# A hybrid decoder layer on 8 cores: the order of keys, values and the delta rule's inversion is changed

**Profile.** How to read it: one execution, slowest core, us unless ns; L and a number is a source line. 1 busy time by engine, 2 the same in 40 slices (tenths; PEclk the granted TensorE clock), 3 DMA queues, 4 the chain that set the end, 5 groups by cost and what they waited for, 6 DMA issues and landing times.

```text
span 367.4 us, 6667 instructions; the slowest of 8 cores (359.9 to 367.4 us)
## 1 busy us (share of the span) xinstructions
PE 317.7 (86%) x2879; PEld 169.7 (46%) x2879; DVE 159.9 (44%) x377; ACT 101.6 (28%) x196; POOL 57.3 (16%) x79
## 2 busy tenths in 40 slices
PE   0698998997999965989899999989999999986664
PEld 0277887734575423445465454325754333321111
DVE  0675999994368152768756542103230101100002
ACT  2653540347123303209131134223221212100001
POOL 0655261050000088830000000000000000000000
PEclk9999999998999989688999999999999999999998
DMA  5999983089997999463699999999999999999992
GB/s 94 314 332 241 323 321 122 0 263 322 319 353 244 313 339 346 186 209 141 232 264 337 326 318 331 351 349 343 339 352 340 348 303 331 339 350 346 352 332 87
DMA packets 16302, 105.19 MB, mean 286 GB/s; under 512 B 1936, under 2 KB 2448, under 8 KB 4240
## 3 DMA queue, kind: packets, MB, share of 16 engines
q1 hardware_dynamic: 14976, 101.39, 82.3%
q10 hardware_dynamic: 1296, 3.36, 3.0%
HBM read 104.48 MB, written 0.26 MB: 285 GB/s over the span
## 4 chain that ended last, share of the span: by engine, by line
PE 59%; DMA 20%; DVE 10%; issue 5%; ACT 2%; SPq 2%; ACTq 0%; DVEq 0%
PE ps L360 24%; DMA late_ring<-wall 9%; DMA buf<-wall 8%; PE ps L475 4%; DMA ring<-wall 3%; DVE buf L1207 3%; PE ps L353 3%; PE ps L664 3%; PE ps L653 2%; PE ps L483 2%; PE ps L515 2%; PE ps L807 2%; PE ps L781 2%; PE ps L829 2%; SPq L302 2%
## 5 line engine op out<-in xcount | busy, mean ns | idle before, releaser
L360 PE MATMUL ps<-ring,h_last 128*64 128x512 f32 x136 | 41.4, 697 | 2.5 <-issue 2.5
L403 PE MATMUL ps<-x_hi,w_hi 128*128 128x512 f32 x64 | 27.3, 426 | 11.0 <-ACT x_hi L922 11.0
L406 PE MATMUL ps<-x_lo,w_hi 128*128 128x512 f32 x64 | 27.4, 428 | 1.5 <-DVE x_lo L1181 1.4
L1498 DVE TENSOR_TENSOR resid<-resid,ps 128x256 f32<-128x256 f32 x6 | 2.3, 418 | 56.0 <-PE ps L360 56.0
L1207 DVE SCALAR_TENSOR_TENSOR buf<-buf,cols 128x509 f32<-128x509 f32 (+2 forms) x24 | 26.2, 1093 | 0.9
L360 PE MATMUL ps<-ring,lhs 128*64 128x512 f32 x104 | 24.1, 597 | 0.4 <-DVE lhs L1505 0.4
L889 POOL TENSOR_TENSOR w_lo<-ring,w_hi 128x1024 fp32r<-128x1024 f32 x8 | 19.6, 2452 | 30.9 <-ACT w_hi L922 30.9
L912 POOL TENSOR_TENSOR tap_tmp<-a_feat,cols 128x128 f32<-128x128 f32 x31 | 12.7, 408 | 50.9 <-ACT a_feat L922 48.5
L403 PEld LDWEIGHTS ps<-x_hi,w_hi 128*128 128x128 f32 x64 | 12.9, 202 | 14.1 <-issue 11.8
L360 PEld LDWEIGHTS ps<-ring,h_last 128*64 128x64 f32 x136 | 10.5, 151 | 16.5 <-issue 15.9
L664 PE MATMUL ps<-lhs,buf 32*32 32x16 f32 (+2 forms) x608 | 9.7, 186 | 9.7 <-issue 9.7
(11 more groups left out here) (305 smaller groups left out, 510.0 us busy)
## 6 DMA issues: line engine op xcount, KB each, us to landing
ring<-wall SPq DMA_DIRECT2D x57, 1024.0 KB, 15.5
buf<-wall SPq DMA_DIRECT2D x19, 1024.0 KB, 20.7
late_ring<-wall SPq DMA_DIRECT2D x9, 1024.0 KB, 24.3
rows<-wall SPq DMA_DIRECT2D x4, 1024.0 KB, 25.7
mem_buf<-wall SPq DMA_DIRECT2D x3, 1024.0 KB, 8.8
buf<-x_t SPq DMA_DIRECT2D x3, 512.0 KB, 10.5
rows<-rows_d ACTq DMA_DIRECT2D x1, 1088.0 KB, 13.7
mem_buf<-mem_d ACTq DMA_DIRECT2D x1, 1024.0 KB, 12.0
```

The source lines that it names most:

```text
L360: ins = t.matmul(ps[e * 64:e * 64 + 64, bank, :], left, w[:, e * HALF:(e + 1) * HALF], start=first, stop=last)
L403: t.matmul(ps[:, bank, :], hi[:, at], x_hi[:, k, :], start=k == 0, stop=False)
L406: t.matmul(ps[:, bank, :], hi[:, at], x_lo[:, k, :], start=False, stop=False)
```

**Starting point.**

| stretch | TensorE | VectorE | GpSimd | clock | DMA |
|---|---|---|---|---|---|
| 10 to 20 | 7.54 | 7.63 | 7.46 | 1.00 | 0.99 |
| 40 to 50 | 10.00 | 9.54 | 3.98 | 1.00 | 0.99 |
| 50 to 60 | 9.02 | 9.76 | 3.72 | 1.00 | 0.45 |
| 70 to 80 | 10.00 | 9.72 | 4.82 | 1.00 | 0.48 |
| 100 to 110 | 10.00 | 5.93 | 0.00 | 1.00 | 0.99 |
| 130 to 140 | 7.52 | 5.94 | 8.51 | 0.83 | 0.99 |
| 140 to 150 | 6.04 | 3.51 | 8.43 | 0.81 | 0.86 |
| 180 to 220 | 38.87 | 21.93 | 0.00 | 1.00 | 0.95 |
| 260 to 300 | 38.93 | 7.54 | 0.00 | 1.00 | 1.00 |
| 300 to 340 | 35.01 | 2.08 | 0.00 | 1.00 | 1.00 |

**Task.**

```python
def hybrid_mixer(h, ...):
    z = h @ w_in     # a1 a2 | q k v | dgate | beta, decay | u, vg | pool | 4 gates of 1024
    a = silu(layernorm(causal_dwconv(a1 * sigmoid(a2), 31 taps) + b))
    q, k, v = silu(causal_dwconv(q k v, 4 taps))          # 4 heads of 128
    o = gated_delta_rule(q, k, v, g, beta)                # needs k, v, g of all tokens before
    o = rmsnorm(o) * silu(dgate)
    c = u * (w_s @ layernorm(vg) + bias)
    p = (trailing means over 2, 4, 8, 16 - x) @ pool_w * scale
    return sum_i(sigmoid(gate_i) * (branch_i @ w_branch_i)) @ w_out

def gated_delta_rule(q, k, v, g, beta):
    decay = exp(gam_i - gam_j) on and under the diagonal
    a = (beta k) k^T * decay, strictly lower
    u, w = inverse(I + a) applied to beta v and beta k exp(gam)
    scan over the chunks: v_new = u - w S;  o = q_dec S + attn v_new;  S = S * e + k_dec^T v_new

x = x + hybrid_mixer(rmsnorm(x)); x = x + cross_attention(rmsnorm(x), mem)
x = x + relu(rmsnorm(x) @ w1)**2 @ w2                     # 1024 -> 4096 -> 1024
return rmsnorm(x)
```

**Change tried.**

- Start: the scale columns come first; x in four parts; the first two heads' high products alternate over pairs of k tiles. GpSimd's subtractions for the low parts (L889) go to VectorE.
- VectorE convolves the four key heads first; value heads are only copied out, and their convolutions stand within and between levels 0 to 2 of the inversion. Their transposes come behind level 5.
- h_last's gain is applied by ScalarE. The masks of the decays are folded into the subtraction (a max or min against a large constant), so GpSimd's multiply by the strict mask goes, and so does VectorE's clipping.
- The key transposes stand between the two halves of the conv tiles, the Gram products ahead of pool and vg, A's transposes within pool and vg.
- q, u and dgate tiles are filler of levels 0 and 1, which had gate tiles before. Each level has two filler places instead of three.
- GpSimd computes all 31 taps for all four feature tiles, once two value heads are convolved.
- The buffer of keys' and values' features is lent from a later unit on, the one of rows earlier.

```diff
 LENT = [(RING + end("kv"), end("gate_o") - 1),
-        (RING + 1 + end("q"), end("xk", 4) - 1),
+        (RING + 4 + end("gate_a", 6), end("xk", 4) - 1),
+        (RING + 1 + end("gate_a", 2), None),
         (RING + 2 + end("gate_a", 4), None),
         (RING + 3 + end("gate_a", 6), None),
...
-            sp.dma_start(ring[:, 0, 0:HALF], wall[0][:, 0:HALF]).then_inc(part_in, 16)
+            sp.dma_start(cols[:, :], cols_d).then_inc(s["cols_in"], 16)
             for n, (first, after) in enumerate(X_PARTS):
                 sp.dma_start(xin[:, first:after, :], x_t[:, first:after, :]).then_inc(x_in[n], 16)
-                if n == 1:
-                    sp.dma_start(ring[:, 0, HALF:D], wall[0][:, HALF:D]).then_inc(raw_in[0], 16)
-            sp.dma_start(ring[:, 0, D:2 * D], wall[0][:, D:2 * D]).then_inc(raw_second, 16)
-            sp.dma_start(const[:, :], const_d).then_inc(s["const_in"], 16)
+                if n == 0:
+                    sp.dma_start(ring[:, 0, 0:D], wall[0][:, 0:D]).then_inc(part_in, 16)
...
-                    low(range(early))
-                    high(range(early, KT))
-                    ins = low(range(early, KT))
-                else:
-                    pe.wait_ge(s["w_lo"], n + 1)
-                    ins = low(range(KT))
-                ins.then_inc(unit_done if n % 2 else s["kv_even"], 1)
-            kv_head(0)
-            kv_head(1)
+                pe.wait_ge(s["w_hi"], n + 1)
+                high(n, range(KT))
+            def kv_head(n):
+                kv_high(n)
+                low(n)
+            for part in range(0, KT, 2):
+                for n in range(2):
+                    if part == 0:
+                        pe.wait_ge(s["w_hi"], n + 1)
+                    high(n, (part, part + 1))
+            low(0)
+            low(1)
+            kv_high(2)
...
-            pe.wait_ge(s["const_in"], 16)
-            pe.wait_ge(s["ms_ready"], 1)
-            for c in range(NC):
-                ins = t.matmul(ps[:, 6, c * P:(c + 1) * P], tok_rstd[:, c:c + 1].to_broadcast([P, P]), ident, start=True,
-                               stop=True)
-            ins.then_inc(s["small_mm"], 1)
-            kv_head(2)
+            kv_head(4)
+            kv_high(5)
             pe.wait_ge(s["bd_rows"], 1)
             t.transpose(ps[:, 5, 0:P], bd_rows[:, :], ident).then_inc(s["small_mm"], 1)
-            kv_head(3)
-            kv_head(4)
+            low(5)
+            kv_head(6)
             pe.wait_ge(s["g_ready"], 1)
             t.matmul(ps[:, 4, 0:16], tri, g_col, start=True, stop=True).then_inc(s["small_mm"], 1)
-            kv_head(5)
+            kv_high(7)
             pe.wait_ge(s["gam_ready"], 1)
             for h in range(HEADS):
                 for c in range(NC):
...
                     ins = t.matmul(ps[:, 4 + h, c * P:(c + 1) * P], g_col[:, n:n + 1].to_broadcast([P, P]), tri,
                                    start=True, stop=True)
                 ins.then_inc(s["rows_mm"], 1)
-            kv_head(6)
-            kv_head(7)
+            low(7)
             def own_rows(w, k, bank, both=1):
...
...
+            def conv(batch):
                 for k in batch:
                     own_rows(slab("conv", k), k, 0, both=2)
                 for k in batch:
                     used("conv", k, hist_rows(tile_of("conv", k), k, 1, both=2))
-            pe.wait_ge(s["dec_pre"], 4)
+            pe.wait_ge(s["h_ready"], 1)
+            pe.wait_ge(s["kv_taken"], 6)
+            conv(range(0, 4))
+            pe.wait_ge(s["dec_ready"], 1)
             pe.wait_ge(s["dec_exp"], 1)
-            pe.wait_ge(s["k_silu"], HEADS)
             for h in range(HEADS):
+                pe.wait_ge(s["k_silu"], h + 1)
                 transposes(4 + h, k_feat[:, h, :], NC).then_inc(s["k_t"], 1)
-            pe.wait_ge(s["kv_taken"], 8)
-            pe.wait_ge(s["a_tok"], 1)
-            for first in range(0, KT, 4):
-                batch = range(first, first + 4)
-                for k in batch:
-                    own_rows(slab("pool_vg", k)[:, 0:HALF], k, 2)
-                for k in batch:
-                    hist_rows(tile_of("pool_vg", k)[:, 0:HALF], k, 1)
...
-            pe.wait_ge(s["pool_copied"], 2)
-            for k in range(4):
-                w = slab("q", k)
...
-            pe.wait_ge(s["v_silu"], HEADS)
-            for h in range(HEADS):
-                pe.wait_ge(s["a_ready"], h + 1)
-                transposes(4 + h, v_feat[:, h, :], NC).then_inc(s["v_t"], 1)
-            pe.wait_ge(s["q_copied"], 2)
-            product("u_dgate", 1, own)
+            def pool_vg(batch):
+                for k in batch:
+                    own_rows(slab("pool_vg", k)[:, 0:HALF], k, 2)
+                for k in batch:
+                    t.matmul(ps[:, 3, :], h_last[:, k, :], tile_of("pool_vg", k)[:, HALF:D], start=k == 0, stop=k == KT - 1)
+                if batch[0] == 0:
+                    pe.wait_ge(s["a_tok"], 1)
+                for k in batch:
+                    used("pool_vg", k, hist_rows(tile_of("pool_vg", k)[:, 0:HALF], k, 1))
+            def with_history(bank, src):
+                for j in range(2):
+                    t.transpose(own_part(ps[:, bank, :], j), src[:, j * P:(j + 1) * P], ident)
+                return t.transpose(hist_part(ps[:, bank, :]), src[:, 2 * P:3 * P], ident)
+            pe.wait_ge(s["kv_taken"], 8)
+            pool_vg(range(0, 4))
+            with_history(0, a_tok).then_inc(s["branch_tr"], 1)
+            pool_vg(range(4, KT))
+            def q_own():
+                pe.wait_ge(s["a_feat"], 1)
+                for k in range(4):
+                    w = slab("q", k)
+                    for e in range(2):
+                        own_rows(w[:, e * HALF:(e + 1) * HALF], 2 * k + e, 0)
+            def q_history():
+                pe.wait_ge(s["pool_copied"], 2)
+                for k in range(4):
+                    for e in range(2):
+                        ins = hist_rows(tile_of("q", k)[:, e * HALF:(e + 1) * HALF], 2 * k + e, 1)
+                    used("q", k, ins)
+            def u_dgate(kts):
+                pe.wait_ge(s["q_copied"], 2)
+                product("u_dgate", 1, own, kts=kts)
             def pool_sums():
...
+            gate_p = lambda kts: gate(0, "gate_p", kts)
+            gate_c = lambda kts: gate(1, "gate_c", kts)
+            gate_a = lambda kts: gate(2, "gate_a", kts)
             def fill(lv, step):
-                work, b, kts = between[lv, step]
-                gate(b, ("gate_p", "gate_c", "gate_a")[b], kts)
-                if work:
-                    work()
+                if (lv, step) == (0, 0):
+                    q_own()
+                elif (lv, step) == (0, 1):
+                    q_history()
+                    pool_sums()
+                elif (lv, step) == (1, 0):
+                    u_dgate(range(0, 4))
+                elif (lv, step) == (1, 1):
+                    u_dgate(range(4, KT))
+                elif (lv, step) == (2, 0):
+                    gate_p([0, 1, 2])
+                    pool_weights()
+                elif (lv, step) == (2, 1):
+                    gate_p([3, 4])
+                    mix()
+                elif (lv, step) == (3, 0):
+                    gate_p([5, 6, 7])
+                    q_features()
+                elif (lv, step) == (3, 1):
+                    gate_c([0, 1, 2])
+                elif (lv, step) == (4, 0):
+                    gate_c([3, 4])
+                    c_features()
+                elif (lv, step) == (4, 1):
+                    gate_c([5, 6, 7])
+                    q_norms()
+                elif (lv, step) == (5, 0):
+                    gate_a([0, 1, 2])
+                else:
+                    gate_a([3, 4, 5])
+                    attn_products()
...
+            pe.wait_ge(s["v_silu"], HEADS)
+            for h in range(HEADS):
+                pe.wait_ge(s["lv_y"], 20 + h + 1)
+                transposes(4 + h, v_feat[:, h, :], NC).then_inc(s["v_t"], 1)
+            proj_p([0, 1])
             pe.wait_ge(s["attn_ready"], 1)
             for c in range(NC):
                 old = state[:, (c + 1) % 2]
...
...
-                        proj_p([2, 3])
+                        proj_c([0, 1])
                     elif c == 2:
                         proj_c([2, 3])
                     else:
-                        gate(3, "gate_o", [0])
+                        gate(3, "gate_o", [0, 1])
                 for h in range(HEADS):
                     if c == 0:
-                        pe.wait_ge(s["lv_y"], 20 + (h + 1 if h < 2 else HEADS))
+                        pe.wait_ge(s["v_tok"], h + 1 if h < 2 else HEADS)
                     elif h % 2 == 0:
                         pe.wait_ge(s["rhs_ready"], 2 * (c - 1) + h // 2 + 1)
                     ins = t.matmul(at_head(u_banks, h), y_m[:, h, c, :], v_tok[:, h, c, :], start=True, stop=True)
                     if h % 2:
```

(141 more changed lines are left out.)

310 lines of the change are left out of this document (143 added, 167 removed).

**Estimate beforehand.** The weight stream and TensorE's progress, which frees its buffers, were taken to bound the kernel. The terms -5 - 17.7 + 1 + 1 + 3 + 1.5 gave -16 us, so 355 us, range 346 to 366.

**After the run.** Change in run time: -1.7%.

The kernel after takes 0.9825 of before, interval 0.9786 to 0.9864: 6.5 us less, some 364.8 against 371.3 us. Predicted were 355 us, 16 us less, range 346 to 366.

The account below looks back on a forecast made before the run.

Parts of the forecast that it names:

- Level 0 starts near 101 us.: Start of the inversion's first level, at 122.8 us before: 5 and 17.7 us earlier, about 1 us of new waits back.
- 5 were taken: Early part: keys' and values' products, ending at 73.0 us before, were to gain 5 us.
- 17.7 us that were to leave the path: Between keys' and values' products and level 0: q, u and gate tiles, values' transposes and a 2.4 us gap leave.
- The length stays near 67 us, as taps leave VectorE and twelve tiles fill TensorE's idle time.: Inversion: takes in 13.4 us of products; taps leave, about 11 us of convolutions come in; 1 us added in the sum.
- Values' transposes and scaling then add 3 us.: After the inversion, ahead of the scan: 3 us added, so that the scan starts near 171 us.
- TensorE's lead at the scan comes back at the end.: Scan to kernel end: what TensorE gains up to the start of the scan comes back nearly whole.
- the cost taken for the buffer that is lent later: Weight stream: one buffer lent later costs it about 1.5 us.
- The rival named in the prediction: Inversion: every level waits longer and the scan waits for taps; 88 us or more, kernel ends at 380 us; no own chance.
- run 50 us beside VectorE: GpSimd's taps, doubled in width: claimed to run some 50 us beside VectorE and stretch its steps.

**Why the prediction was wrong.**

**Main cause of the measured outcome.** The change starts the first level of the inversion 22.0 us earlier (98.5 for 120.5 us, mean of the cores). That is why it is faster. It is only 6.5 us faster since the inversion then lasts 75.4 us where it lasted 64.8. Some 9 us more of TensorE's work stand in it, and its length grew by about that: the idle time took in little of it. That idle time (11.4 us before, 11.6 after) was no wait for VectorE that more tiles could fill. It was instructions that came late: gaps of 0.4 to 4.7 us, each ended 0.9 to 1.6 us after a 16 KB block of 256 instructions had landed, with a fallen clock behind the longer ones. Joining the small products in pairs took 19.8 us out of the levels (55.6 for 75.4): some 5 us of products, 6.7 us of idle time, and 8 us by the clock (0.96 for 0.82). The kernel went to 343.1 us (half of the products then have a wrong left side, so this prices them and is no kernel to use). Two smaller losses come on top: work that now stands between the levels and the scan (6.5 us, 3 forecast), and a granted clock of 0.81 on some cores (3 to 4 us of the time).

**"Level 0 starts near 101 us."** Right in the number: 98.5 us. The products of keys and values end at 64.9 us (mean; 71.2 before), 6.3 us earlier where 5 were taken. With the subtractions put back on GpSimd they ended at 67.4: having them on VectorE, away from beside its multiply-adds, was worth 2.5 us of it. Of the 17.7 us that were to leave the path behind them, q's tiles for the own rows (3.60 us) did not: as first filler of level 0 they still run ahead of its first product. Two things left in their place that the sum did not have: products of the pooling (1.1 us), and a low clock. Behind the gap of 2.43 us stood the first pool tiles at a granted clock of 0.53, core 2 before, then the same 16 products in core 1 after:

```profile
88.22 3.55 PE L475 MATMUL ps<-ring,h_last 128*64 128x256 f32 x16 [2.43 <-issue]
```

```profile
81.41 1.95 PE L476 MATMUL ps<-ring,h_last 128*64 128x256 f32 x16
```

That the whole stretch still came out near the forecast (15.7 us shorter in the mean, for 16.7) is in part luck.

**"The length stays near 67 us, as taps leave VectorE and twelve tiles fill TensorE's idle time."** This is the step that failed: plus 1 us forecast, plus 10.6 measured. By what stands in the two traces the levels took in some 9 us of products and not 13.4 (q's history 1.9, u and dgate 7.0, pooling 1.1, less one gate tile of 0.9), and that is nearly what their length grew by, 7 us on the two cores that were never at 0.81 and 10.6 in the mean of all. Two runs show why. With 12 convolution steps and 30 of 31 taps left out, VectorE 13 and GpSimd 45 us less busy, the levels lasted 76.3 us and the time did not fall (0.991 of before; the kernel after 0.9825). On the cores with a mean clock over 0.92 it was the same to 0.1 us (356.6 and 356.5). So VectorE's load did not set the length. With the q, u and dgate tiles put back ahead of level 0 it started 11.8 us later, and the time rose by 4 us (5.6 on the cores with a mean clock over 0.92): 4 to 6 us of 11.8 had been hidden, the rest added. The prediction had all but 1 us hidden. It read the engine that was busy beside the idle time (VectorE, 13.2 us of taps) as its cause, where the trace had "issue", a gap without a releaser, and where VectorE itself was busy for only 15.0 of the 30 us from 130 to 160.

**What is left of the length.** With the tiles back ahead of level 0, the levels still lasted 69.8 us and not 64.8, though 22 gate tiles stood behind their first product and 23 before: 2.2 us more of idle time, the rest busy time at a clock of 0.80 for 0.87. Which part of the reordering does this was not tried.

**"Values' transposes and scaling then add 3 us."** 6.5 measured. Behind level 5 stand the transposes (1.97 us), and ahead of the scan also two gate tiles and two projection tiles (1.94 us each pair) that stood within level 5 or behind the scan's first products. The transposes alone are within the 3 us; the four tiles were not in the sum. Core 1 after:

```profile
164.63 2.07 PE L682 MATMUL ps<-lhs,buf 64*64 64x64 f32 x32
166.63 1.94 PE L362 MATMUL ps<-ring,h_last 128*64 128x512 f32 x8
168.50 1.97 PE L355 MATMUL ps<-const,buf 128*128 128x128 f32 x16
170.40 1.94 PE L362 MATMUL ps<-mem_buf,branch_t 128*64 128x512 f32 x8
172.40 1.16 PE L723 MATMUL ps<-buf 128*128 128x128 f32 x8
```

**"TensorE's lead at the scan comes back at the end."** Right, on the cores without the low clock. From the scan's first product to the end: 176.7 and 177.5 us on these two cores of after, 179.3 in the mean before, and 180.0 and 179.8 with joined products in after and before, though those start the scan 21 and 14 us earlier. The stream of weights kept pace; the cost taken for the buffer that is lent later (1.5 us) is not seen.

**A second loss, not forecast: the clock at 0.81.** On some cores of the kernel after the granted clock stays at 0.81 for 100 us and more after the inversion (cores 4 and 5 from 164 to 323 us; cores 2, 3, 6 and 7 to 272 to 274, and there it first falls to 0.81 at 113 to 114 us, within the levels). Core 5, then core 0, same execution:

```profile
200.00:300.00 100.00, 97.04 (x426) 45.31 (x424) 19.49 (x48) 22.57 (x46) 0.00 (x0) 0.81 0.97 321
```

```profile
200.00:300.00 100.00, 96.45 (x500) 44.66 (x498) 19.67 (x49) 24.63 (x50) 0.00 (x0) 1.00 1.00 339
```

In six of the seven executions behind the 0.9825, two or four cores (always neighbouring pairs) had a mean clock of 0.89 to 0.90, and the slowest of these was 2.6 to 6.6 us longer than the slowest of the others. The seventh had none and took 361.6 us. The other cores took 356.5 us on average, 9.4 less than the cores of the kernel before (365.9). So some 3 to 4 of the 9.5 us missing to the forecast are this, and the levels and what stands behind them the rest. The kernel before is not free of it: 4 of 25 executions of it had such cores, for 11 of 12 of after. All 21 executions with VectorE relieved or with the subtractions on GpSimd had them. With the tiles ahead of level 0 one of ten did (four cores at 0.80 to 0.82), with joined products one of twelve over the three kernels. So the tiles in levels 0 and 1, together with all the small products there, make it frequent. What sets it off is open. The Trainium skill ("TensorE: Matmul & The Clock Gate", Part 1) knows a third state at 13/16, 81.2%, by a current limit on a whole die; the figure agrees with the 0.81, but here pairs of cores were held and not dies (two of after's cores, 0 and 1, were never at 0.81 while 2 and 3 of the same die were).

**The sum again, from the runs.** With joined products in both kernels, and so with less of the late supply and of the low clock, the change gives: level 0 22.6 us earlier, levels 4.7 us longer, 5.9 us more behind them, 0.3 in the rest, together 11.7 us in the mean span (351.3 to 339.6) and 11.8 us in the time. With all products it gives 6.5, and 9.4 on the cores that kept a mean clock over 0.92. The forecast of 16 needed two things more that no run had: idle time in the levels that takes in all the moved work, and nothing but the values' transposes behind them.

**The rival named in the prediction** (GpSimd's wider taps run 50 us beside VectorE and stretch each level) had the taps right, 45.8 us busy, but not their effect: with 30 of the 31 left out the levels were as long.

**What to carry to other kernels.**

Idle time whose releaser is "issue" is not simply a slot for filler. Look at where in a run it falls: in the middle of equal products, a constant number of instructions apart, it is the supply of instructions, and the remedy is fewer instructions (joined products, wider right sides), not other work beside it. Before moving work into a gap, ask what ends the gap; before crediting a load that leaves an engine, ask whether the path waits for that engine in that stretch. And add what a gap does to the clock: removing 576 of 1465 products of the levels was worth 21.7 us where their own time was some 5.

**What the hardware showed that was not expected.**

- A stretch of 128 small fp32 products (1.24 us of work) uses up a whole block of 256 instructions, and 2.3 to 2.4 us passed from the start of a block's DMA to the first product behind it. TensorE went on 0.9 to 1.6 us after a block had landed, in all 84 gaps of the levels over 0.4 us in the two kernels, one of them beside an idle weight stream.
- A gap of 3.6 us was followed by 3.4 us at a granted clock of 0.50, one of 4.0 us by 6.8 us.
- GpSimd's subtraction of 128x1024 took 2.45 us before, VectorE's of the same tile 1.22 us; beside GpSimd's, VectorE's multiply-adds took 1087 ns for 750.
